# Later modulation multiplied on VectorE and only summed over partitions on TensorE; RG-LRU gates in five PSUM banks

**Profiler page.** One profiled execution on the slowest core, in us unless ns is written; L12 is line 12 of the kernel. 1 busy time (PEld: TensorE's weight loads), 2 busy tenths in 40 slices (PEclk: granted clock), 3 DMA queues, 4 the chain that ended last, 5 costly groups with the idle time before them and its releaser, 6 DMA issues.

```text
span 3047.6 us, 41565 instructions
## 1 busy us (share of the span) xinstructions
PE 2889.9 (95%) x16355; PEld 2467.1 (81%) x16355; DVE 1821.9 (60%) x2188; ACT 1244.7 (41%) x2089; POOL 1425.2 (47%) x1015
## 2 busy tenths in 40 slices
PE   7999987999899999999999999989899999999998
PEld 6877676766689999878777887867789999978877
DVE  4101087544667444588877366769868444478886
ACT  4211165666543322333324487645443322233322
POOL 1311054666334444587851121167534444478870
PEclk9999998999999999999999999989999999999999
DMA  6675473000322232233342233342221332332241
GB/s 235 229 268 220 157 204 105 1 1 28 104 92 84 89 111 96 106 118 118 110 128 96 96 114 105 102 138 63 96 94 66 104 116 89 135 118 87 90 180 62
DMA packets 215312, 346.83 MB, mean 114 GB/s; under 512 B 31910, under 2 KB 124110, under 8 KB 209998
## 3 DMA queue, kind: packets, MB, share of 16 engines
q1 hardware_dynamic: 215118, 344.17, 33.5%
HBM read 259.18 MB, written 84.94 MB: 113 GB/s over the span
## 4 chain that ended last, share of the span: by engine, by line
PE 69%; POOL 12%; DVE 8%; ACT 4%; issue 4%; DMA 2%; SPq 1%; POOLq 0%; ACTq 0%; DVEq 0%
PE psum L1068 19%; PE psum L1260 9%; PE psum L723 8%; POOL d_slot L1200 6%; PE psum L3012 5%; PE psum L726 4%; PE psum L1365 3%; PE psum L1713 3%; PE psum L1242 2%; PE psum L472 1%; PE psum L2668 1%; PE psum L288 1%; PE psum L895 1%; PE psum L2650 1%; PE psum L2651 1%
## 5 line engine op out<-in xcount | busy, mean ns | idle before, releaser
L1260 PE MATMUL psum<-d_slot 128*128 128x512 f32 x2016 | 466.7, 391 | 10.2 <-DVE yacc L1305 5.3
L1260 PEld LDWEIGHTS psum<-d_slot 128*128 128x128 f32 x2016 | 378.5, 188 | 94.1 <-DVE yacc L1305 7.0
L1068 PE MATMUL psum<-AT,w_slot 128*128 128x288 f32 x2688 | 369.1, 296 | 5.5 <-ACT u_s L1445 3.1
L1068 PEld LDWEIGHTS psum<-AT,w_slot 128*128 128x128 f32 x2688 | 362.5, 189 | 5.9 <-POOL w_slot L1033 5.9
L1200 POOL TENSOR_TENSOR d_slot<-down_a,d_slot 128x512 fp32r<-128x512 f32 x168 | 300.1, 1810 | 72.3 <-ACT d_slot L1191 72.1
L723 PE MATMUL psum<-WT,AT 128*128 128x512 f32 (+1 forms) x1296 | 280.2, 375 | 2.4 <-ACT stage L782 2.4
L659 POOL TENSOR_TENSOR WT<-RAW,WT 128x1024 fp32r<-128x1024 f32 (+3 forms) x32 | 100.8, 3177 | 379.1 <-ACT WT L648 379.1
L1068 PE MATMUL psum<-s_hi,w_slot 128*128 128x288 f32 x1344 | 269.0, 295 | 3.3 <-issue 1.7
L723 PEld LDWEIGHTS psum<-WT,AT 128*128 128x128 f32 x1296 | 229.0, 188 | 50.9 <-issue 5.9
L1033 POOL TENSOR_TENSOR w_slot<-RAW,w_slot 128x512 fp32r<-128x512 f32 x112 | 155.8, 1402 | 224.6 <-ACT w_slot L1029 224.6
L1068 PEld LDWEIGHTS psum<-s_hi,w_slot 128*128 128x128 f32 x1344 | 215.4, 188 | 4.1 <-issue 2.1
(11 more groups left out here) (485 smaller groups left out, 5890.5 us busy)
## 6 DMA issues: line engine op xcount, KB each, us to landing
ada_raw<-ada_w SPq DMA_DIRECT2D x20, 2048.0 KB, 8.1
RAW<-ffn_w SPq DMA_DIRECT2D x40, 1024.0 KB, 6.5
hidden<-hid SPq DMA_DIRECT2D x56, 576.0 KB, 3.0
down_a<-hidden SPq DMA_DIRECT2D x48, 512.0 KB, 6.1
RAW<-ffn_w SPq DMA_DIRECT2D x48, 512.0 KB, 7.3
RAW<-w_in_odd SPq DMA_DIRECT2D x5, 2048.0 KB, 7.9
feat_even<-stage SPq DMA_DIRECT2D x36, 256.0 KB, 2.0
x<-mix_x SPq DMA_DIRECT2D x18, 512.0 KB, 2.6
```

Of the source, the lines that this page charges most:

```text
L1068: mm = nc.tensor.matmul(psum[:, bank + b, 0:HB], w_slot[p][:, w, k, :], TOKENS[p][x][:, k, b * HB:(b + 1) * HB], start=(begins and k == 0 ...
L1260: mm = nc.tensor.matmul(psum[:, D_RING[q % 3] + pair % 2, :], slot[:, 0, x, k, pair * P:(pair + 1) * P], slot[:, 1, w, k, :], start=(k == ...
```

**Old kernel.**

| | us |
|---|---|
| median of 3 runs | 3045.15 (3043.16 to 3049.63) |
| profiled execution | 3049.38, span 3047.6 |
| TensorE busy | 2889.9 (95%) |
| VectorE busy | 1821.9 (60%) |
| ScalarE busy | 1244.7 (41%) |
| GpSimd busy | 1425.2 (47%) |
| chain of work that ended last | TensorE 69%, GpSimd 12%, VectorE 8%, ScalarE 4% |

**Task.**

```python
silu_ctx = jax.nn.silu(c_ctx)[None]
silu_c = jax.nn.silu(c)
...
    sh_ap, sc_ap, gt_ap, sh_mp, sc_mp, gt_mp = split_mod(silu_ctx @ ada_w[l] + ada_b[l])
...
def rglru(xc, w_r, b_r, w_i, b_i, lam, h0):
    B, T, W = xc.shape
    xb = xc.reshape(B, T, LRU_BLOCKS, LRU_BD)
    r = jax.nn.sigmoid(jnp.einsum('btnd,nde->btne', xb, w_r).reshape(B, T, W) + b_r)
    i = jax.nn.sigmoid(jnp.einsum('btnd,nde->btne', xb, w_i).reshape(B, T, W) + b_i)
    log_a = (-LRU_C * r.astype(F32)) * jax.nn.softplus(-lam.astype(F32))
    a = jnp.exp(log_a)
    u = jnp.sqrt(-jnp.expm1(2.0 * log_a)) * (i * xc).astype(F32)
```

**Patch.** The later modulation is cut into ten slots of 1,024 columns, loaded in 40 pieces of 1 MB through three buffers. VectorE multiplies each piece by the conditioning vector, which is now one number per partition, and adds into an accumulator for each of the two vectors: four operations of 128 x 1024 per piece. TensorE then only sums an accumulator over the partitions, with a stationary matrix that has one column of ones: eight matmuls of 256 columns and two transposes per slot. The steps are spaced by 1,040 columns instead of 960, and loads have a schedule of their own. In the RG-LRU both gates of a round are multiplied at the first step into five banks side by side, ScalarE makes each by one Sigmoid at the second step, the later steps come one unit earlier, and VectorE's order in a round changes.

```diff
         RAW = Region(RAW0, SCR0)("RAW", [P, 4096])
-        ada_raw = Region(SCR0, END)("ada_raw", [P, 2, 2, 2048])
+        adaR = Region(SCR0, SCR0 + 32 * K)
+        ada_raw = [adaR(f"ada_raw{r}", [P, 2, 1024]) for r in range(3)]
+        ada_acc = [adaR("ada_acc0", [P, 2, 1024]), Region(gate_row_at, AT0)("ada_acc1", [P, 2, 1024])]
         modR = Region(gate_row_at, AT0)
         silu_w = modR("silu_w", [P, KD, 32])
-        mod_line = modR("mod_line", [P, 512])
+        mod_line = modR("mod_line", [P, 256])
+        silu_t = modR("silu_t", [P, KD, 2])

         ATf = AT[:].bitcast(F32)
         WTf = WT[:].bitcast(F32)
...
+
+
+
+
+
+        SLOTS = 10
+        PIECES = KD // 2
         STRIPS = 4
-        MOD_BANK, MOD_TURN_BANK = 4, 5
+        MOD_BANK = 4
         FIRST_MOD_BANK = 5
         KH2 = KD // 2
         mod_half = [[Region(AT0 + 4 * T * (KD * r + KH2 * h), WT0)(f"mod_half{h}{r}", [P, KH2, 2, 512]) for r in range(2)] for h in range(2)]
...
             sc = slice(KD + KH2 * h, KD + KH2 * h + KH2)
             nc.vector.scalar_tensor_tensor(pre_scale[:, 0, 0, sl, :], modc[:, 0, sc, :], 1.0, gains[:, 0, 0, sl, :], ALU.add, ALU.mult).then_inc(first_kept, 1)

-        def super_at(n):
-
-            return (n + 1) // 3, 2048 * ((n + 1) % 3)
-
-        def mod_raw(i):
-            return ada_raw[:, i % 2, :, :]
-
-        def mod_load(sp, i):
-            l, at = super_at(i // PAIRS)
-            q = i % PAIRS
-            if i >= 2:
-                sp.wait_ge(mod_used, i - 1)
-            sp.dma_start(mod_raw(i), ada_v[l][:, 2 * q:2 * q + 2, at:at + 2048]).then_inc(mod_in[i % 2], 16)
-
-        def mod_tensor(pe, i):
-            n, q = i // PAIRS, i % PAIRS
-            pe.wait_ge(mod_in[i % 2], 16 * (i // 2 + 1))
-            if q == 0 and n:
-                pe.wait_ge(mod_row, n)
-            if i == 0:
-                pe.wait_ge(first_kept, 2)
+        def slot_at(n):
+            at = 2048 + 1024 * n
+            return at // 6144, at % 6144
+
+        def mod_load(sp, r):
+            l, at = slot_at(r // PIECES)
+            q = r % PIECES
+            if r >= 3:
+                sp.wait_ge(mod_part, 4 * (r - 2))
+            sp.dma_start(ada_raw[r % 3][:, :, :], ada_v[l][:, 2 * q:2 * q + 2, at:at + 1024]).then_inc(mod_in[r % 3], 16)
+
+        def mod_multiply(dve, r):
+            n, q = r // PIECES, r % PIECES
+            dve.wait_ge(mod_in[r % 3], 16 * (r // 3 + 1))
+            if q == 0 and n >= 2:
+                dve.wait_ge(mod_turned, n - 1)
+            for i in range(2):
+                for who in range(2):
+                    acc, w, c = ada_acc[n % 2][:, who, :], ada_raw[r % 3][:, i, :], silu_c[:, 2 * q + i, who:who + 1]
+                    if q or i:
+                        dve.wait_ge(mod_part, 4 * r + 2 * i + who - 1)
+                        nc.vector.scalar_tensor_tensor(acc, w, c, acc, ALU.mult, ALU.add).then_inc(mod_part, 1)
+                    else:
+                        nc.vector.tensor_scalar(acc, w, c, None, ALU.mult).then_inc(mod_part, 1)
+
+        def mod_tensor(pe, n):
+            pe.wait_ge(mod_part, 4 * PIECES * (n + 1))
+            if n:
+                pe.wait_ge(mod_kept, n)
+            else:
                 pe.wait_ge(proj_kept[1], 3)
-            for k in range(2):
+            for who in range(2):
                 for j in range(STRIPS):
-                    mm = nc.tensor.matmul(psum[32 * j:32 * j + 32, MOD_BANK, :], silu_w[:, 2 * q + k, :], mod_raw(i)[:, k, 512 * j:512 * j + 512],
-                                          start=(q == 0 and k == 0), stop=(q == PAIRS - 1 and k == 1))
-            mm.then_inc(mod_used, 1)
+                    mm = nc.tensor.matmul(psum[32 * j:32 * j + 32, MOD_BANK, 0:256], pick[:, who, :], ada_acc[n % 2][:, who, 256 * j:256 * j + 256],
+                                          start=who == 0, stop=who == 1)
+            mm.then_inc(mod_sum, 1)

         def mod_turn(pe, n):
             pe.wait_ge(mod_row, n + 1)
-            if n:
-                pe.wait_ge(mod_kept, n)
-            for m in range(4):
-                mm = nc.tensor.transpose(psum[:, MOD_TURN_BANK, m * P:(m + 1) * P], mod_line[:, m * P:(m + 1) * P], ident[:, :])
+            for m in range(2):
+                mm = nc.tensor.transpose(psum[:, MOD_BANK, 256 + m * P:256 + (m + 1) * P], ada_acc[n % 2][:, 0, m * P:(m + 1) * P], ident[:, :])
             mm.then_inc(mod_turned, 1)

         def mod_copy(dve, n):
-            dve.wait_ge(mod_used, PAIRS * (n + 1))
-            if n:
-                dve.wait_ge(mod_turned, n)
-            else:
-                dve.wait_ge(first_turned, 2)
-            nc.vector.tensor_copy(mod_line[:, :], psum[:, MOD_BANK, :]).then_inc(mod_row, 1)
+            dve.wait_ge(mod_sum, n + 1)
+            nc.vector.tensor_copy(ada_acc[n % 2][:, 0, 0:256], psum[:, MOD_BANK, 0:256]).then_inc(mod_row, 1)

         def mod_keep(dve, n):
-            l, at = super_at(n)
+            l, at = slot_at(n)
             c = at // P
             dve.wait_ge(mod_turned, n + 1)
-            turned_ = psum[:, MOD_TURN_BANK, :].rearrange("p (m j w) -> p j m w", m=4, j=STRIPS)[:, :, :, 0:2]
-            nc.vector.tensor_tensor(in_strips(modc[:, l, c:c + 16, :]), turned_, in_strips(ada_bias[:, l, c:c + 16, :]), ALU.add).then_inc(mod_kept, 1)
+            turned_ = psum[:, MOD_BANK, 256:512].rearrange("p (m j w) -> p j m w", m=2, j=STRIPS)[:, :, :, 0:2]
+            nc.vector.tensor_tensor(in_strips(modc[:, l, c:c + 8, :]), turned_, in_strips(ada_bias[:, l, c:c + 8, :]), ALU.add).then_inc(mod_kept, 1)

         def pre_scales(dve, chain, l, sub):
             chain.link(nc.vector.scalar_tensor_tensor(pre_scale[:, l, sub, :, :], modc[:, l, 24 * sub + 8:24 * sub + 16, :], 1.0, gains[:, l, 2 * sub, :, :], ALU.add, ALU.mult))
...
             kind, _, feats = group_shape(0, c)
             return (GROUPS[0][c][1] if kind == "T" else TB) + 32

-        LATER = PAIRS * SUPERS
-        FIRST_PRODUCT, PRODUCT_EVERY = 1500, 960
+        LATER = 2 * SLOTS
+        FIRST_PRODUCT, PRODUCT_EVERY = 1700, 1040
         GATES_BEHIND = 3
...
+            t0 = sum(unit_cost(cc) * units(cc) for cc in range(1, c)) + unit_cost(c) * u
+            at = lambda r: max(0, FIRST_PRODUCT + PRODUCT_EVERY * (r - 4) // 2)
+            return [r for r in range(3, PIECES * SLOTS) if t0 <= at(r) < t0 + unit_cost(c)]

         def products_before(c, u):

...
+                        elif q:
+                            mod_turn(pe, q // 2 - 1)
                         gates_tensor(pe, q - GATES_BEHIND)
             if l == 0:
-                mod_turn(pe, SUPERS - 1)
+                mod_turn(pe, SLOTS - 1)

         def proj_vector(dve, chain, l):
             if l:
                 decay_vector(dve, chain)
                 return
             for q in range(LATER):
-                if q and q % PAIRS == 0:
-                    mod_copy(dve, q // PAIRS - 1)
-                    mod_keep(dve, q // PAIRS - 1)
+                mod_multiply(dve, 2 * q)
+                if q and q % 2 == 0:
+                    mod_copy(dve, q // 2 - 1)
+                mod_multiply(dve, 2 * q + 1)
+                if q and q % 2 == 0:
+                    mod_keep(dve, q // 2 - 1)
                 gates_vector(dve, chain, q - GATES_BEHIND)
-            mod_copy(dve, SUPERS - 1)
-            mod_keep(dve, SUPERS - 1)
-            dve.wait_ge(mod_kept, SUPERS)
+            mod_copy(dve, SLOTS - 1)
+            mod_keep(dve, SLOTS - 1)
+            dve.wait_ge(mod_kept, SLOTS)
             gate_ends(dve, chain)

         def proj_scalar(act, chain, l):
             if l == 0:
                 for s in range(2):
                     sp.wait_ge(at_low[s], (5, 4)[s])
-                for q in range(2):
-                    mod_load(sp, q)
+                for r in range(3):
+                    mod_load(sp, r)
             for c in range(1, N_GROUPS):
                 kind, iters, feats = group_shape(l, c)
                 g, (c0, width, _), base = 8 * l + c, GROUPS[l][c], uses_before(l, c)
                         decay_sync(sp, units_before(c) + u)
                         continue
                     gates_sync(sp, c, u)
-                    for q in products_at(c, u):
-                        if q + 2 < LATER:
-                            mod_load(sp, q + 2)
+                    for r in loads_at(c, u):
+                        mod_load(sp, r)
             if l:
                 sp.wait_ge(gl_scanned, 4)
                 sp.dma_start(level_mask[:, :, :], A["level_mask"]).then_inc(gl_in, 16)
...
             else:
                 engine.wait_ge(gl_early, 64)

+        gate_psum = psum[:, 3:8, :].rearrange("p b n -> p (b n)")
+        GATE_PARTS = [[(0, 512), (512, 1024), (1024, LT)], [(0, 1536 - LT), (1536 - LT, 2048 - LT), (2048 - LT, LT)]]
+
         def lru_gate(pe, n, g):
             c, d = n // 2, n % 2
             pe.wait_ge(l_mat_in, 16 * (c + 1))
```

(95 more changed lines are left out.)

**Effect.** New time over old: 1.0025, so close to no change.

| | before | after |
|---|---|---|
| median of 15 runs each, us | 3049.63 (3042.68 to 3058.04) | 3055.42 (3051.16 to 3060.3) |
| profiled span, us | 3047.6 | 3055.7 |
| VectorE busy, us | 1821.9 | 2027.1 |
| TensorE busy, us | 2889.9 | 2868.2 |

The ratio is 1.0025, with a 95% interval of 1.0017 to 1.0033. The change made the kernel slower, by about 7.6 us by this ratio (the two medians lie 5.8 us apart).

What follows compares the result with a forecast made beforehand. TensorE was taken to set the pace in the first layer's in-projection: about 30 us saved less 9 of waits gives 21, plus 6 in the second layer's, 27 us in sum; predicted 3018 us, 2999 to 3041 in 8 cases of 10.

Steps and rivals of the forecast that it cites:

- The modulation's matmuls shrink from 38.5 us by about 30: First layer's in-projection, TensorE: 80 matmuls of 256 columns replace 320 of 512, 4.8 us, 8 with hand-overs; about 30 saved.
- VectorE has about 205 us of work in a stage of 240, and so keeps up: First layer's in-projection: multiply-adds 169 us, plain products some 20, plus existing work; VectorE keeps up at about 85% load.
- Some 9 us of waits for in-order hand-overs and for GpSimd together: First layer's in-projection: TensorE waits now and then for VectorE; 9 us taken off the 30, keeping 21.
- In-order waits of VectorE for TensorE's sums and turns, within the same 9 us: First layer's in-projection: VectorE's in-order waits make TensorE wait now and then; no separate size, part of the 9 us.
- The RG-LRU's waits, 6 us: Second layer's in-projection: five banks and earlier evacuation end nearly all TensorE's 6.8 us wait for the gate's Exp; 6 us.
- The way to the other side: VectorE a third slower throughout, 250 us of multiplies, 3060 us: First in-projection: beside GpSimd and transfers 189 us become 250, VectorE sets the stage, about 3060 us; chance of slower 0.13.

**Why the prediction was wrong.**

**The main cause.** The change moved the multiplication of the later modulation to VectorE, into a stage in which GpSimd makes four subtractions of 9 us each to split the weights, and these subtractions made VectorE late. TensorE stood idle for 35.3 us before the sums of the accumulators. With the subtractions taken out of the stage (ScalarE filled the low halves of the weights instead, with other numbers) the changed kernel fell from 3055.42 to 3028.35 us and TensorE's idle time there to 13.5 us, while the same edit left the kernel before where it was (3047.71, one run). That pair of runs shows the subtractions as the cause. The traces show two ways in which they acted.

The larger way is through VectorE itself. While a subtraction runs, VectorE's multiplies are held until it ends: the longest took 9.85 us beside a median of 1.28. Over the four subtractions the holds come to some 29 us: 140 multiply-adds at a mean of 1390 ns against 1276 (16.0), 20 products at 1057 against 745 (6.2), and 6.4 in one operation of the mLSTM's gates. Only the last two holds, of 6.4 and 8.6 us, came right ahead of sums that TensorE waited for; without the subtractions those two waits were 15.1 us shorter together.

The Trainium skill describes such holds, on its page "SBUF — State Buffer", section "Who interferes with whom": VectorE and GpSimd share a pair of ports to SBUF, the pair is an exclusive lock for a whole instruction, and beside a GpSimd instruction that reads SBUF VectorE needs it for two SBUF inputs or in its two-port modes. The trace agrees with that rule: an addition of two SBUF operands of 100 x 4 took 6.59 us, until the subtraction ended, while reductions with one input ran in 0.2 us beside it.

The other way is through the order of loads. SyncE issues them one after another, and a load of weights waits until the subtraction before it is done. SyncE waited 12.3 us for the second subtraction, with loads of the modulation behind that load of weights. VectorE stood idle until they had landed, and TensorE waited 11.7 us for VectorE's sum. Without the subtractions this wait was 6.8 us shorter. No run separates the two ways; their sizes are read from the traces.

**What the prediction said, step by step.**

- *The modulation's matmuls shrink from 38.5 us by about 30.* Nearly right. They took 13.3 us where 8 were allowed, hand-overs included, so 25.2 were saved. The estimate of 4.8 us for 80 matmuls was half of what it should have been, since the profile shows each of these float32 matmuls as two records: the 320 before were 160 instructions.
- *VectorE has about 205 us of work in a stage of 240, and so keeps up.* The size was right: without holds a multiply-add took 1.28 us against the 1.21 forecast. The conclusion was not. TensorE asks for a slot's sum at a fixed place in its order, and a mean load of 85% says nothing about a stop of 6 to 9 us ahead of such a place.
- *Some 9 us of waits for in-order hand-overs and for GpSimd together.* This is the step that failed. The waits for accumulators were 35.3 us, and 4.0 us at an eviction came to them. GpSimd was taken to slow VectorE a little, where it stopped it, and late loads were not named, and so put at nothing: of the 35.3 us, 11.7 were the wait behind the late loads, and 22.7 the two waits behind held operations and the late turn (VectorE's wait for TensorE's transposes of a slot, ahead of its next multiplies). The trace before had the sign of the holds: a copy of 4 x 2 numbers on VectorE took 4.76 us, ended at 265.78, and GpSimd's subtraction at 265.76. In the kernel before, VectorE's and GpSimd's timelines read as follows.

```profile
261.02 4.76 DVE L2129 COPY m_new<-m_step 4x2 f32<-4x2 f32 x1
```

```profile
256.76 9.00 POOL L659 TENSOR_TENSOR WT<-RAW,WT 128x4096 fp32r<-128x4096 f32 x1 [51.24 <-ACT WT L648]
```

  It cost nothing there, because TensorE was busy throughout that stretch. A copy of 4 x 36 numbers ran in 0.17 us during a subtraction in the kernel after, so not every copy is held; no run here shows what decides it.
- *In-order waits of VectorE for TensorE's sums and turns, within the same 9 us.* They were named and priced too low. VectorE idled 40.8 us for the turns. With the addition behind the turn placed one piece later the change came out level with the kernel before (ratio 1.0000, 0.9991 to 1.0009), and without the subtractions the same move took off 10.4 us, to 3017.96.
- *The clock* was not in the forecast. After the long waits the granted clock was at the lower level for a while (0.92 and 0.88 as the mean of two stretches that had been at 1.00), and the projection's own matmuls took 234.5 us instead of 230.6 (153.3, 52.0 and 29.2 against 151.1, 51.6 and 27.9).
- *The RG-LRU's waits, 6 us.* Right, and a little low. TensorE's wait for the gate's Exp went from 6.8 us to none. That half alone on the kernel before gave a ratio of 0.9972, some 8.5 us; the gates' matmuls themselves also went from 37.2 to 34.2 us busy there, and to 32.6 in the whole change.
- *The way to the other side: VectorE a third slower throughout, 250 us of multiplies, 3060 us.* The time came near, the mechanism did not. The multiplies were 5% slower than forecast, not 33%, and took 206 us with the holds. What counted was where single holds and late loads fell: in front of sums that TensorE needed.

**The sum.** Of the stage: 25.2 us less of modulation matmuls, 35.3 us of waits for accumulators, 1.6 us more of waits for evictions, 3.9 us more in the projection's matmuls make +15.6; the stage grew by 15.3. The second in-projection gave back 8.7. That leaves 6.6 of the 7.6 us measured. With the subtractions and the late turn both away the change measured 3017.96 us, 28.6 below the 3046.55 of the kernel before beside it, with waits of 7.8 us where 9 were forecast. That kernel leaves out work that the result needs, since its low halves are not the remainders, so the time is not one to be had. But it shows that without the subtractions and the late turn the sum of the forecast was about right, if partly by luck: less came from the modulation's matmuls than forecast (25.2 against 30) and more from the RG-LRU (8.5 against 6).

**What stays open.** How much of the 27 us each of the two ways took was not tried alone: no run holds VectorE without delaying the loads, and none issues the modulation's load ahead of the weights. The wait of 4.0 us at an eviction goes the second way too, as far as the trace tells: the eviction waited for a store that SyncE issued behind a load of weights, and that load went out at 109.80 us, when the first subtraction ended (109.78). Without the subtractions this wait was 1.0 us. What makes up the waits of 13.5 us that remained without the subtractions was tried only for the turn's order, which brought them to 7.8.

**What to carry to other kernels.**

Before work is moved to VectorE, look at what GpSimd does in that stage: a subtraction there can be a stop for VectorE's multiplies and additions, not a slowdown, and it can cost up to its whole length if another engine waits for VectorE's result in order. Look also at what stands in the order of the engine that issues the loads: a load that waits for GpSimd can delay the loads behind it. A tiny operation on VectorE that takes microseconds in the profile before, and ends with an operation of GpSimd, points to such a stop, even where it is free today. Where two engines hand slots back and forth, let the consumer's small follow-up operation stand one piece later in the order, so that the long operations do not wait behind it.

**What the runs showed of the hardware.**

Cutting GpSimd's subtraction into four did not let VectorE pass for nothing: the four parts of a group took 9.5 to 12.7 us instead of some 9, the longest multiply fell from 9.85 to 3.42 us, and the kernel took 3062.62 us, not less than the 3055.42 with whole subtractions.
